# Loading and normalizing x at the start of an eight-core encoder layer: eight x buffers instead of five, small tables in pieces or later

**Profile.** The page is one execution under the profiler, slowest core; times in us unless marked ns, Lnnn a source line. Parts: engine busy times, 40 slices in busy tenths (PEclk is TensorE's granted clock), DMA queues, the critical chain, the costliest instruction groups (busy, mean ns, idle before and its releaser), DMA issues.

```text
span 1260.1 us, 18061 instructions; the slowest of 8 cores (1255.9 to 1260.1 us)
## 1 busy us (share of the span) xinstructions
PE 1189.2 (94%) x6156; PEld 568.7 (45%) x6156; DVE 504.4 (40%) x848; ACT 529.0 (42%) x1019; POOL 79.3 (6%) x165
## 2 busy tenths in 40 slices
PE   3777999999999999999999999989999999999997
PEld 0324644444444455454445445444444444444443
DVE  0458433333332254556565365542212212212245
ACT  3445377777778543444554354331111111111232
POOL 1000100000000000000000000001111111110000
PEclk9887999999999999999999999999999999999999
DMA  9855262022122222322332331015656644529624
GB/s 227 248 160 140 41 94 34 17 35 34 34 44 41 45 43 49 51 51 51 58 57 46 56 54 30 1 23 95 105 95 111 107 78 79 89 47 245 156 100 167
DMA packets 27176, 102.06 MB, mean 81 GB/s; under 512 B 3408, under 2 KB 5584, under 8 KB 23504
## 3 DMA queue, kind: packets, MB, share of 16 engines
q0 software_dynamic: 20304, 63.14, 30.5%
q1 hardware_dynamic: 6784, 37.78, 8.9%
HBM read 155.64 MB, written 8.39 MB: 130 GB/s over the span
## 4 chain that ended last, share of the span: by engine, by line
PE 88%; DMA 5%; DVE 3%; ACT 2%; issue 2%; DVEq 0%; SPq 0%; ACTq 0%
PE pb L218 88%; DMA s_arena<-xt 2%; DMA s_gain<-xt 2%; DVE s_hT L218 1%; ACT s_arena L218 1%; DVE s_arena L218 1%; DMA s_yaT<-xt 1%; ACT s_wsl L218 0%; ACT s_rs L218 0%; SPq L218 0%; DVEq L1267 0%; ACTq L216 0%; DVEq L216 0%; DVE s_yaT L218 0%; ACT s_stat L218 0%
## 5 line engine op out<-in xcount | busy, mean ns | idle before, releaser
L218 PE MATMUL pb<-s_hT,s_wsl 128*128 128x512 bf16 (+1 forms) x3456 | 756.7, 372 | 5.9 <-DVE s_hT L218 3.2
L218 PEld LDWEIGHTS pb<-s_hT,s_wsl 128*128 128x128 bf16 x3456 | 326.4, 99 | 369.1 <-issue 21.2
L218 ACT ACTIVATE s_arena<-pb 128x512 bf16<-128x512 f32 (+8 forms) x720 | 341.6, 511 | 311.6 <-PE pb L218 253.4
L218 PE MATMUL pb<-s_arena 128*128 128x512 bf16 (+3 forms) x864 | 214.9, 312 | 12.2 <-ACT s_arena L218 6.6
L218 DVE TENSOR_TENSOR s_arena<-pb,s_arena 128x512 f32<-128x512 f32 x96 | 78.0, 813 | 259.4 <-PE pb L218 254.9
L218 ACT ACTIVATE s_arena<-pb,s_mb 128x512 f32<-128x512 f32 x64 | 43.6, 687 | 240.1 <-PE pb L218 240.1
L218 PE MATMUL pb<-s_arena,s_cbf 128*128 128x512 bf16 (+2 forms) x472 | 133.2, 311 | 0.9 <-ACT s_arena L218 0.9
L218 DVE TENSOR_TENSOR s_arena<-s_arena 64x512 bf16<-64x512 f32 (+2 forms) x144 | 111.5, 775 | 40.4 <-ACT s_arena L218 34.0
L218 PEld LDWEIGHTS pb<-s_arena 128*128 128x128 bf16 x864 | 82.1, 98 | 97.5 <-issue 18.9
L218 POOL DMA_DIRECT2D s_wsl<-w_in x92 | 48.6, 529 | 963.2 <-PE pb L218 946.1
L218 DVE TENSOR_TENSOR s_arena<-s_arena,s_rope 128x512 f32<-128x512 f32 (+3 forms) x136 | 89.8, 660 | 4.6 <-DVE s_arena L218 0.6
(11 more groups left out here) (55 smaller groups left out, 466.6 us busy)
## 6 DMA issues: line engine op xcount, KB each, us to landing
s_wsl<-w_in POOLq DMA_DIRECT2D x92, 512.0 KB, 5.6
y<-s_arena SPq DMA_DIRECT2D x16, 512.0 KB, 2.7
s_yaT<-xt SPq DMA_DIRECT2D x7, 1024.0 KB, 8.7
s_wsl<-wba POOLq DMA_DIRECT2D x16, 256.0 KB, 4.7
s_hT<-xr SPq DMA_DIRECT2D x4, 1024.0 KB, 16.9
s_hT<-wout POOLq DMA_DIRECT2D x8, 512.0 KB, 34.2
s_ybT<-xt SPq DMA_DIRECT2D x3, 1024.0 KB, 13.4
s_gain<-xt SPq DMA_DIRECT2D x3, 1024.0 KB, 16.7
```

What stands on the lines that cost most here:

```text
L218: ins = getattr(engine, fn[0])(**fn[1])
```

**Timings so far.**

| | before |
|---|---|
| time, median of 3 (lowest to highest) | 1264.55 us (1264.3 to 1266.21) |
| profiled execution | 1261.92 us |
| span of its slowest core | 1260.1 us |
| TensorE busy | 1189.2 us (94%) |
| VectorE busy | 504.4 us (40%) |
| ScalarE busy | 529.0 us (42%) |
| GpSimd busy | 79.3 us (6%) |
| moved by DMA | 102.06 MB, mean 81 GB/s |

**Computes.**

```python
h = rms_norm(x, norm_gain)                     # x: 2048 tokens x 2048 per batch element
proj = h @ w_in                                # 11776 columns
qa, ka, va, ga, qb, kb, vb, gb, za, zb = split(proj)
qa, ka = axial_rotary(rms_norm(qa)), axial_rotary(rms_norm(ka))   # 8 and 2 heads
ya = grid_gqa_attention(qa, ka, va) * silu(ga)           # dense, bidirectional
yb = dilated_windows(partial_rotary(qb), partial_rotary(kb), vb) * silu(gb)
merged = sigmoid(za + b0) * (ya @ w_branch_a) + sigmoid(zb + b1) * (yb @ w_branch_b)
out = rms_norm(x + merged @ w_out, final_norm_gain)
```

**Patch.**

- Eight x buffers. The three that join them are the two halves of `hT` for the last token slice (each once, with rows of 256 elements), and the arena area of the gates `sga`. Pieces 8 to 11 go into buffers 0 to 3, pieces 12 to 15 into buffers 6, 7, 0, 1.
- The first four pieces are issued, then four weight blocks, then the next four pieces.
- The matrix of ones is written on chip by VectorE instead of being loaded as a part of `cbf`; `cbf` and the merge bias are loaded after slice 1 has been scaled.
- The rotary table is loaded in four pieces by token slice.
- The order of the projections of branch A becomes q0, q1, g0, g1, q2, g2, ...; q0 and q1 may run before keys and values are done, g0 waits until they are. Before, q0 and g0 could run before.
- Several `yield`s are added, at which the list scheduler chooses anew.

```diff
-        ones_bf = cbf[:, 128:256]
+        ones_bf = ones_t[:]
...
-        for h in range(8):
-            wlist.append((("qa", h), wsrc(w_in, QA0 + h * 128), 16))
-            wlist.append((("ga", h), wsrc(w_in, GA0 + h * 128), 16))
+        for nm, base, h in [("qa", QA0, 0), ("qa", QA0, 1), ("ga", GA0, 0), ("ga", GA0, 1)] + \
+                [(nm, base, h) for h in range(2, 8) for nm, base in (("qa", QA0), ("ga", GA0))]:
+            wlist.append(((nm, h), wsrc(w_in, base + h * 128), 16))
...
-        xbs += [g4(gain[:]), g4(af(10752, 12800))]
-        xbk += [["gain"], ["xb4"]]
-        NXB = len(xbs)
+        xbs.append(g4(gain[:]))
+        xbk.append(["gain"])
+        for i in range(2):
+            xbs.append(hT[:, 8 * i:8 * i + 8, 1536:2048].bitcast(F32))
+            xbk.append([("hT", k, 3) for k in range(8 * i, 8 * i + 8)])
+        xbs += [g4(af(10752, 12800)), g4(af(6144, 8192))]
+        xbk += [["xb4"], ["xb5"]]
+        XBUF = (0, 1, 2, 3, 4, 5, 6, 7, 0, 1, 2, 3, 6, 7, 0, 1)
+        XNEXT = {XBUF.index(XBUF[g]) if g < 12 else (g - 6 if g < 14 else g - 6): g for g in range(8, 16)}
...
+        def rope_load(s):
+            sl = slice(512 * s, 512 * (s + 1))
+            S.dma("sp", rope[:, :, sl], ropeA_d.rearrange("a p t -> p a t")[:, :, sl], "c_rope%d" % s, writes=[rope_all[s]])
...
-        S.dma("pool", cbf[:], cbf_d, "c_cbf", writes=["cbf"])
-        MEMSET(eps_t[:], EPS, ["eps"])
-        MEMSET(one_t[:], 1.0, ["one"])
-        for g in range(NXB):
+        S.dma("sp", qkg[:], qkg_d, "c_qkg", writes=["qkg"])
+        MEMSET(ones_t[:], 1.0, ["ones"], eng="dve")
+        MEMSET(eps_t[:], EPS, ["eps"], eng="dve")
+        MEMSET(one_t[:], 1.0, ["one"], eng="dve")
+        for g in range(4):
             xload(g)
         for g in (1, 2, 3, 3):
-            w_issue(xbk[g])
-        S.dma("sp", qkg[:], qkg_d, "c_qkg", writes=["qkg"])
-        S.dma("sp", mb[:], mb_d, "c_mb", writes=["mb"])
-        for s_ in range(2):
-            S.dma("sp", rope[:, s_, :], ropeA_d[s_], "c_rope%d" % s_, writes=[rope_all[s_]])
+            w_issue(XK[g])
+        for g in range(4, 8):
+            xload(g)
+        rope_load(0)
+        rope_load(1)
...
         def head_sums():
...
                 X.setf(("ss", s), bank + 1)
+                yield
             X.setf("sums_done")
...
         def head_scale():
...
-                    if g + NXB < 16:
-                        xload(g + NXB)
-                    X.bump("xl")
+                    if g in XNEXT:
+                        xload(XNEXT[g])
+                        X.setf(("xl", XNEXT[g]))
+                    if g == 5 or g == 9:
+                        rope_load(2 if g == 5 else 3)
+                    if g == 7:
+                        S.dma("sp", mb[:], mb_d, "c_mb", writes=["mb"])
+                        S.dma("pool", cbf[:], cbf_d, "c_cbf", writes=["cbf"])
+                        w_issue()
+                        w_issue()
...
         def projA():
             yield from ge("sc", 8)
-            for h in range(8):
-                if h == 1:
+            for nm, h in [("qa", 0), ("qa", 1), ("ga", 0), ("ga", 1)] + [(nm, h) for h in range(2, 8) for nm in ("qa", "ga")]:
+                if (nm, h) == ("ga", 0):
+                    yield from ge("kv_done", 1)
                     yield from ge("sums_done", 1)
-                    yield from ge("kv_done", 1)
...
         def attA_S():
-            yield from ge("sc", 15)
+            yield from ge("sc", 13)
```

More of the change, by code:

```diff
@@ L368, in build_nc @@
         stat = sb("s_stat", [128, 64], F32)
+        ones_t = sb("s_ones", [128, 128], BF16)
         pb = [es.enter_context(nc.psum_tensor("pb%d" % i, [128, 512], F32)) for i in range(8)]
@@ L479, in rk @@
             return rope_all
-        rope_all = ["ropeC", "ropeS"]
+        rope_all = [("rope", s_) for s_ in range(4)]
         def g4(ap2d):
@@ L489, in build_nc @@
         xbk.append([("ybT", h) for h in range(4)])
-        xbs += [g4(gain[:]), g4(af(10752, 12800))]
-        xbk += [["gain"], ["xb4"]]
-        NXB = len(xbs)
+        xbs.append(g4(gain[:]))
[7 more added lines that the diff above has]
+        XNEXT = {XBUF.index(XBUF[g]) if g < 12 else (g - 6 if g < 14 else g - 6): g for g in range(8, 16)}
+        XB = [xbs[i] for i in XBUF]
+        XK = [xbk[i] for i in XBUF]
         sqs = [wsl[:, 6 + i, :, :].rearrange("p k c -> p (k c)").rearrange("p (k n) -> p k n", k=4) for i in range(2)]
@@ L497, in xload, with split2, xrow @@
         def xload(g):
-            S.dma("sp", xbs[g % NXB], xt_d[g].rearrange("p (k n) -> p k n", k=4), "x%d" % (g % NXB), writes=xbk[g % NXB])
-        S.dma("sp", gnt[:], gn_d, "c_gnt", writes=["gnt"])
-        S.dma("pool", cbf[:], cbf_d, "c_cbf", writes=["cbf"])
-        MEMSET(eps_t[:], EPS, ["eps"])
-        MEMSET(one_t[:], 1.0, ["one"])
-        for g in range(NXB):
+            S.dma("sp", XB[g], xt_d[g].rearrange("p (k n) -> p k n", k=XB[g].shape[1]), "x%d" % XBUF[g], writes=XK[g])
+        def rope_load(s):
+            sl = slice(512 * s, 512 * (s + 1))
+            S.dma("sp", rope[:, :, sl], ropeA_d.rearrange("a p t -> p a t")[:, :, sl], "c_rope%d" % s, writes=[rope_all[s]])
+        def split2(ap, n):
+            return ap if n == 512 else ap.rearrange("p (u n) -> p u n", n=n)
+        def xrow(g, j):
+            ap = XB[g]
+            return ap[:, j, :] if ap.shape[1] == 4 else ap[:, 2 * j:2 * j + 2, :]
+        S.dma("sp", gnt[:], gn_d, "c_gnt", writes=["gnt"])
+        S.dma("sp", qkg[:], qkg_d, "c_qkg", writes=["qkg"])
[3 more added lines that the diff above has]
+        for g in range(4):
             xload(g)
         for g in (1, 2, 3, 3):
-            w_issue(xbk[g])
-        S.dma("sp", qkg[:], qkg_d, "c_qkg", writes=["qkg"])
-        S.dma("sp", mb[:], mb_d, "c_mb", writes=["mb"])
-        for s_ in range(2):
-            S.dma("sp", rope[:, s_, :], ropeA_d[s_], "c_rope%d" % s_, writes=[rope_all[s_]])
+            w_issue(XK[g])
[3 more added lines that the diff above has]
+        rope_load(1)
         for nm, items in (("pj", [0, 1, 2, 6, 7]), ("S", [3, 4, 5]), ("sq", [0, 1]), ("std", [0, 1]), ("qn", [0]),
@@ L529, in head_sums @@
                     g = 4 * s + q
-                    yield from ge("xl", g + 1 - NXB)
-                    ACT(sqs[g % 2], xbs[g % NXB], AF.Square, xbk[g % NXB], [("w", 6 + g % 2)])
+                    yield from X.until(lambda: g < 8 or ("xl", g) in X.flags)
+                    n = XB[g].shape[2]
+                    ACT(sqs[g % 2] if n == 512 else sqs[g % 2].rearrange("p k (u n) -> p (k u) n", n=n), XB[g], AF.Square, XK[g],
+                        [("w", 6 + g % 2)])
                     yield
@@ L534, in head_sums @@
                         MM(pb[bank][:], ones_bf, sqs[g % 2][:, j, :], (q == 0 and j == 0), (q == 3 and j == 3),
-                           [("w", 6 + g % 2), "cbf"], [PS(bank)], inc=(j == 3))
+                           [("w", 6 + g % 2), "ones"], [PS(bank)], inc=(j == 3))
                     yield
                 X.setf(("ss", s), bank + 1)
+                yield
             X.setf("sums_done")
@@ L553, in head_scale @@
                         k = 4 * q + j
-                        STT(hT[:, k, s * 512:(s + 1) * 512], xbs[g % NXB][:, j, :], gnt[:, k:k + 1], rs_,
-                            xbk[g % NXB] + ["rs0", "gnt"], [("hT", k, s)])
+                        n = XB[g].shape[2]
+                        STT(split2(hT[:, k, s * 512:(s + 1) * 512], n), xrow(g, j), gnt[:, k:k + 1], split2(rs_, n),
+                            XK[g] + ["rs0", "gnt"], [("hT", k, s)])
                         if j < 3:
                             yield
-                    if g + NXB < 16:
-                        xload(g + NXB)
-                    X.bump("xl")
+                    if g in XNEXT:
[8 more added lines that the diff above has]
+                        w_issue()
                     X.setf("sc", g + 1)
@@ L583, in rope_post @@
             b2 = yield from X.alloc("pj")
-            MM(pb[b2][:], ones_bf, sqv[i], True, True, [("sq", i), "cbf"], [PS(b2)])
+            MM(pb[b2][:], ones_bf, sqv[i], True, True, [("sq", i), "ones"], [PS(b2)])
             X.free("sq", i)
@@ L598, in rope_post @@
             yield from X.alloc("t1")
-            TT(t1, qn, rope[:, 0, t0:t0 + 512], ALU.mult, ["qn", "ropeC"], ["t1"])
+            TT(t1, qn, rope[:, 0, t0:t0 + 512], ALU.mult, ["qn", ("rope", t0 // 512)], ["t1"])
             yield
             yield from X.alloc("t2")
-            TT(t2[0:64], qn[64:128], rope[64:128, 1, t0:t0 + 512], ALU.mult, ["qn", "ropeS"], ["t2a"])
+            TT(t2[0:64], qn[64:128], rope[64:128, 1, t0:t0 + 512], ALU.mult, ["qn", ("rope", t0 // 512)], ["t2a"])
             yield
-            TT(t2[64:128], qn[0:64], rope[0:64, 1, t0:t0 + 512], ALU.mult, ["qn", "ropeS"], ["t2b"])
+            TT(t2[64:128], qn[0:64], rope[0:64, 1, t0:t0 + 512], ALU.mult, ["qn", ("rope", t0 // 512)], ["t2b"])
             X.free("qn", 0)
```

(30 more changed lines are left out.)

**Estimate beforehand.** The first 130 us were taken to be bound by x arriving, not by TensorE; 17 us of idle time and about 5 us of clock sum to 22 us saved, giving 1243 us, range 1231 to 1256.

**Outcome.** The edit saved 0.99% of the run time.

The changed kernel took 1252.31 us (median of 4 runs) against 1264.42 us before; the ratio is 0.9901, with a 95% interval of 0.9881 to 0.9922. That is 12 us less, inside the predicted range of 1231 to 1256 us, and a little over half of the 21.5 us that were forecast. The profiled execution took 1252.89 us. Unless medians over the eight cores are named, numbers from a profile are those of its slowest core (core 2 before, core 1 after).

A forecast was written before the change was run, and what follows sets the result against it.

The forecast's parts named there:

- The start of the kernel is bound by x arriving, and TensorE's waits there reach the end of the kernel.: First 130 us: bound by x arriving, not TensorE; after 106 us TensorE sets the end, so 22 us saved reach it.
- The feared new waits in the attention stretch: Dense attention stretch: new order and yields disturb it, for example 28 us of new waits, giving 1270 us; slower had chance 0.05.
- 17 of 40.7 us idle saved; some 24 us remain, and from about 45 us on TensorE stays busy.: First 130 us: TensorE's 40.7 us idle falls to some 24, saving 17 us, with enough work from about 45 us.
- the arrival times: Loads of x: slice 1 arrives near 45 us, slices 2 and 3 near 60 and 78, with four weights in between.
- The scaling of slice 0 starts near 20 us instead of 29.: Head: 4.2 MB of x for slice 0 take 13 us at 318 GB/s, so its scaling starts near 20 us, not 29.
- 5 us back from the clock.: TensorE's granted clock was 0.78 from 80 to 90 us, losing 2 us; denser work returns about 5 us over such stretches.
- A yield lets the root of slice 0 go before the square of piece 4.: ScalarE held slice 0 until 25.9 us for piece 4, which it does not need; a yield lets the reciprocal root go first.
- Removed: the wait for cbf.: Start of the kernel: TensorE's 12.3 us idle behind the load of cbf is removed.

**Why the prediction was right in direction and nearly twice too large.**

The main cause of the gain is the three additional x buffers. With five buffers and all the rest of the change the kernel took 1260.2 us (ratio 0.9966 to the kernel before), with eight 1252.31 us (0.9901): two thirds of the gain, 8.2 of 12.5 us. The split is not exact, since with five buffers the list scheduler also puts the work in another order. With eight buffers the loads wait less for a piece to be scaled first (32.2 us in total instead of 94.5); the DMA engines were busy 0.91 of the time from 24 to 80 us instead of 0.84, the last two slices had their reciprocal roots 12 and 9.7 us sooner, and TensorE's idle time from 80 to 120 us fell from 8.7 to 1.0 us.

Point by point:

- *The start of the kernel is bound by x arriving, and TensorE's waits there reach the end of the kernel.* Right. Behind 160 us TensorE waits as before (16.1 us in total before, 15.9 us after), so what was saved in the head was saved at the end. The feared new waits in the attention stretch did not come.
- *17 of 40.7 us idle saved; some 24 us remain, and from about 45 us on TensorE stays busy.* This term failed, by half. Medians over the eight cores of TensorE's idle time in the first 160 us are 44.2 us before and 35.6 us after: 8.6 us saved. Up to 45 us TensorE idled 25.7 us, close to the 24 us that were to remain; but 9.8 us of idle time followed from 45 to 160 us, where the forecast had none. The step behind it that failed is the arrival times: slice 1 was to arrive near 45 us, slice 2 near 60 and slice 3 near 78, but their last pieces were squared at 51.6, 68.9 and 92.9 us. The forecast put four weights between the pieces. There were six, and cbf: the program text places the last two and cbf behind the scaling of slice 1, but GpSimd's program has no wait there, and they left at 20 us. With a dependence that really holds them until then, and the order of every engine's program as it was, slices 1 to 3 had their roots 6.5 to 6.8 us sooner and the kernel took 1248.3 us (0.9864): 4.7 us of the missing 9. For slice 3 a second reason stands beside it: its last two pieces were issued only at 77.85 us, when two pieces of slice 2 had been scaled and their buffers were free, and the DMA engines moved nothing from 76 to 78 us. What that costs was not run.
- *The scaling of slice 0 starts near 20 us instead of 29.* It started at 24.5 us instead of 29.5. The last piece of the slice was squared from 18.8 us on; the square (1.9 us), its sums (1.9 us) and the reciprocal root follow before the first scaling, and the forecast had no time for them.
- *5 us back from the clock.* Half of it came. What the granted clock cost in the first 160 us (busy time times what the clock lacks to full speed, medians of the cores) was 11.1 us before and 8.6 us after, 2.5 us less, with 6.6 to 13.1 us on single cores after. TensorE still meets waits between 24 and 80 us: after a wait of 6.5 us that ended at 43.9 us the granted clock was 0.50, the lower of its two levels (1.2 GHz), until 48 us, and 16 matmuls of 256 columns took 3.10 us; the same 16 took 1.91 us from 49.96 us on. With the weights held, the wait of 6.5 us was gone, the clock from 80 to 120 us was 1.00 in place of 0.86, and 2.2 us more came back (6.4 us lost). Not all of the loss followed a wait: from 94 to 108 us 0.81 was granted, between the two levels, while TensorE was busy all the time, on the slowest core and one more; no run shows why. The count also leaves out part of the start: up to 24 us the rows give a granted clock of 1.00, and yet four matmuls of 512 columns took 1.87 us there, as they did at 0.50 (1.86 us).
- *A yield lets the root of slice 0 go before the square of piece 4.* Right in effect, and half of the cause. The root came at 22.9 us instead of 27.9 us, and is as early with five buffers (23.85 us). But the program that the scheduler writes for the kernel before with that yield alone has every engine's instructions in the same order as without. The scheduler models transfers in the order of issue, so with the weights issued ahead of piece 4 it expects that piece later. Only both together put the root first: without the yield, the changed kernel's program has the square of piece 4 ahead of the root again. That follows from the programs, and was not run by itself.
- *Removed: the wait for cbf.* Gone, but worth little: the first sums then wait for the first square, and TensorE started at 11.5 us against 12.3 us. The 24 us of idle time that the forecast kept had room for this.

A rival for the missing part falls: that pieces 4 and 5 are late because they go into hT in rows of 1 KB. In rows of 8 KB piece 4 was squared at 26.4 instead of 41.8 us, but then pieces 6 and 7 in their short rows came last, and the kernel took 1252.78 us (0.9907), the same. With the weights held as well it took 1247.41 us (0.9866), the same as with the weights held alone. So what counted here is the number of bytes ahead of the last piece of a slice. This agrees with the Trainium skill, DMA: Bandwidth & Descriptors, section "Issuing engines are not separate DMA queues": transfers issued by the scalar, sync or gpsimd engine run on the same 16 DMA engines and interleave. Here 2 weights and cbf in GpSimd's queue moved the roots of three slices, whose pieces are in the queue of SyncE, by 6.5 us.

What stays open: which of the other parts (the weights issued ahead of piece 4, q1 as filling work, the ones written on chip) make up the 4.3 us that are not due to the buffers, all the more as with five buffers TensorE's idle time and the clock's loss up to 160 us (43.0 and 11.6 us) are nearly those of the kernel before (44.2 and 11.1 us); and the last 4 to 5 us to the forecast. With the weights held, the DMA engines are busy all of the time from 24 to 80 us, so what is left there would have to come from fewer bytes, or from other work for TensorE while it waits; neither was tried.

**What to carry to other kernels.**

Where loads fill a fixed set of buffers, find out from the DMA share of the stretch, and from what the issuing engine waits for, whether the loads wait for buffers (here 0.84 busy, and more buffers helped) or for the engines that move them (near 1.00 busy from 20 to 60 us, and holding bytes back helped). An instruction's place in a program text holds back nothing on a queue that waits for nobody: read from the trace when it left, and give it a dependence if it must not go earlier. Before a gain is booked, list all that is in flight ahead of the last piece that ends the wait, not only what the text places there.

**What was unexpected of the hardware.**

Issuing a load took SyncE well under 1 us as a rule, but in the changed kernel, from the second of the two pieces in rows of 1 KB on, three issues in a row took 7.21, 7.14 and 18.89 us, so that everything behind them in that queue stood until 38.2 us. With the two pieces placed last of the four, SyncE was held again (an issue of two pieces took 22.36 us, the next of two tables 18.00 us); with five buffers and no short rows, all first issues were done by 6.9 us. The DMA engines were busy all that time (1.05 from 20 to 40 us); why the issues take so long, and whether that costs the kernel anything, no run shows.

While weights moved through GpSimd's queue, the pieces in short rows got little: piece 4, issued within the first 5 us, was not there before 41.8 us in rows of 1 KB, and in rows of 8 KB it was there at 26.4 us. From 20 to 40 us SyncE's queue, in which the pieces in rows of 1 KB stood first, moved 0.91 MB and that of GpSimd 2.93 MB.
